# Work before the first gather put in another order: weight requests, squares, modulation sums and layer 1's row

**Profile.** How to read it: one execution, slowest core, us unless ns; L and a number is a source line. 1 busy time by engine, 2 the same in 40 slices (tenths; PEclk the granted TensorE clock), 3 DMA queues, 4 the chain that set the end, 5 groups by cost and what they waited for, 6 DMA issues and landing times. The chain is left out here.

```text
span 3412.9 us, 29507 instructions
## 1 busy us (share of the span) xinstructions
PE 2747.1 (80%) x8444; PEld 1521.8 (45%) x8444; DVE 2353.9 (69%) x5519; ACT 1149.7 (34%) x3390; POOL 1154.8 (34%) x1085
## 2 busy tenths in 40 slices
PE   3898798799888779767899779886889877777776
PEld 2576444255555337444444337444445322222222
DVE  6675778867779955677688855796588954445444
ACT  1132233367423232542223322672233322322222
POOL 0010144422233233234444433343444433333332
PEclk9896899998899889868999989787999999999999
DMA  7684599987899899889999999999999999999997
GB/s 258 251 301 136 205 418 420 416 294 259 320 380 372 328 374 405 332 342 400 415 419 404 415 389 407 349 375 340 414 418 415 411 406 422 413 421 405 422 421 326
DMA packets 266715, 1247.25 MB, mean 365 GB/s; under 512 B 20117, under 2 KB 106533, under 8 KB 135351
## 3 DMA queue, kind: packets, MB, share of 16 engines
q0 software_dynamic: 156064, 1106.97, 80.8%
q1 hardware_dynamic: 110482, 138.36, 11.4%
q10 hardware_dynamic: 8, 0.06, 0.0%
HBM read 1243.18 MB, written 7.36 MB: 366 GB/s over the span
## 5 line engine op out<-in xcount | busy, mean ns | idle before, releaser
L1550 PE MATMUL psum<-space 128*128 128x512 f32 x3456 | 1718.4, 637 | 397.0 <-ACT space L1593 358.4
L1677 POOL DMA_INDIRECT space<-in_peer_uv,expert x1024 | 1122.1, 1096 | 1958.8 <-PE psum L1550 1414.6
L1620 DVE CUSTOM_DVE_ANT_0 space<-space,h 128x1024 f32<-128x1024 f32 x1024 | 1249.2, 1223 | 751.3 <-DMA space<-in_peer_uv,expert 711.1
L1550 PEld LDWEIGHTS psum<-space 128*128 128x128 f32 x3456 | 662.4, 201 | 1217.3 <-issue 587.7
L1582 ACT ACTIVATE space<-space 128x2 f32<-128x2 f32 x512 | 103.9, 203 | 1582.4 <-DVE space L1620 1580.9
L700 PE MATMUL psum<-space 128*128 128x256 f32 (+2 forms) x1584 | 379.5, 398 | 79.6 <-DMA space<-in_w_out_c 32.9
L700 PEld LDWEIGHTS psum<-space 128*128 128x128 f32 x1584 | 311.9, 199 | 153.8 <-issue 78.9
L1593 ACT ACTIVATE space<-ident,space 128x128 f32<-128x128 f32 x864 | 298.5, 387 | 2.7 <-PE psum L1550 1.7
L1226 PE MATMUL psum<-space 128*128 128x256 f32 x1024 | 268.6, 390 | 10.0 <-DVEq L566 7.5
L1226 PEld LDWEIGHTS psum<-space 128*128 128x128 f32 x1024 | 200.2, 197 | 146.4 <-issue 118.3
L1585 ACT ACTIVATE space<-space,gate 128x1 f32<-128x1 f32 x1024 | 245.6, 287 | 16.8
(11 more groups left out here) (177 smaller groups left out, 1818.5 us busy)
## 6 DMA issues: line engine op xcount, KB each, us to landing
space<-in_peer_w_q SPq DMA_DIRECT2D x32, 1024.0 KB, 20.2
space<-in_ada_w SPq DMA_DIRECT2D x12, 2048.0 KB, 15.7
space<-in_ada_w POOLq DMA_DIRECT2D x24, 1024.0 KB, 5.7
space<-in_w_in_c SPq DMA_DIRECT2D x24, 1024.0 KB, 20.5
space<-in_peer_uv,expert POOLq DMA_INDIRECT x1024, 10.1
space<-in_w_out_ab SPq DMA_DIRECT2D x8, 1024.0 KB, 8.5
space<-skewed SPq DMA_DIRECT2D x32, 256.0 KB, 6.3
space<-in_w_out_c SPq DMA_DIRECT2D x8, 1024.0 KB, 24.8
```

The source lines that it names most:

```text
L1550: last = nc.tensor.matmul(b.bank[part][:, :], b.diag2[:, n % DIAGS, :], b.pairs[:, p % PAIRS, 1, part * BANK:(part + 1) * BANK], start=(p ...
L1620: dve.tensor_tensor_reduce(out=row, in0=row, in1=b.h[:, tile(q), :], scale=1.0, scalar=0.0, op0=ALU.mult, op1=ALU.add, accum_out=b.dots2[: ...
L1677: pool.indirect_dma_start(out=b.pair_rows[q % PAIRS], out_offset=None, in_=ins["peer_uv"], in_offset=bass.IndirectOffsetOnAxis(ap=b.expert ...
```

**Starting point.**

| | us |
|---|---|
| median of 3 runs | 3417.99 (3413.17 to 3449.45) |
| profiled execution | 3414.66, span 3412.9 |
| first gather issued | 393.69 |
| TensorE / VectorE / ScalarE busy in the span | 80% / 69% / 34% |
| granted TensorE clock, mean | 0.919 |
| granted clock, 275 to 290 us | 0.50 |

**Computes.**

```python
cond = jax.nn.silu(c)
for l in range(DEPTH):
    mod = cond @ ada_w[l] + ada_b[l]
    sh_m, sc_m, g_m, sh_f, sc_f, g_f = jnp.split(mod[:, None, :], 6, axis=-1)
    h = rms_norm(x, norm_mix_g[l]) * (1.0 + sc_m) + sh_m
    y = mixer_ab(h, w_in_ab, ...) if l % 2 == 0 else mixer_c(h, w_in_c, ...)
    x = x + g_m * y
    h = rms_norm(x, norm_ffn_g[l]) * (1.0 + sc_f) + sh_f
    x = x + g_f * peer_ffn(h, peer_w_q[l], peer_sub_keys[l], peer_u[l], peer_v[l])
return rms_norm(x, final_norm_g)

# mixer_ab: proj = h @ w_in -> q_lat, kv_lat, k_pe, bq, bk, bv; normed latents give q and kv;
#           softmax attention of 8 heads, differential attention of 8 heads, merged @ w_out
# peer_ffn: q = h @ w_q; top 16 of 128 scores in each half; top 16 of the 256 pairs; gelu(u . h) * gate; sum of v
```

**Modification.**

- Opening: `x` is loaded ahead of the third chunk of `ada_w`; ScalarE squares all four tiles and takes the roots; of the fourth chunk VectorE adds up only the first half of the depth, and TensorE takes the second half as matmuls with `c_exp` spread over columns.
- The projection's part is `early`, so that its weights and the chunks of `ada_w` beside it are requested when the gather stage begins. The two norms that used the squares no longer compute them.
- The part of the modulation sums is gone; the eight sums are matmuls at the head of the latents' part, and ScalarE copies six of them.
- GpSimd loads layer 1's chunks when the last piece of layer 0 has been used, and in another order. VectorE takes two steps of them at each tick of the latent heads and one at each tick up to the end of the attention. Half 1's projection starts 12 ticks into the head transposes.
- Layer 1's row is added up in 12 ticks of the transposes and the output projection (one matmul and one or two VectorE steps each), no longer in the choice.

```diff
-            load_chunk(sp, 2)
...
+            sp.dma_start(b.x[:, :, :], ins["x"][0].rearrange("(t p) d -> p t d", p=P)).then_inc(s_x_in, 16)
+            load_chunk(sp, 2)
...
             for g, pairs in enumerate(modulation_sums(b, 0, EARLY)):
+                if g == final:
+                    pe.wait_ge(landed[g % ADA_SLOTS], 16 * (g // ADA_SLOTS + 1))
+                    for k in range(KD // 2, KD):
+                        nc.tensor.matmul(b.bank[g][:, :], b.c_exp[:, k:k + 1].to_broadcast([P, P]),
+                                         b.ada_slots[g % ADA_SLOTS][:, k, :], start=(k == KD // 2), stop=False)
...
+            for t in range(T):
+                act.activation(b.h[:, t, :], b.x[:, t, :], ACT.Square, accum_out=b.ss[:, FIRST_SS[t]:FIRST_SS[t] + 1]
+                               ).then_inc(s_squared, 1)
...
-                        lambda eng, steps, g, bank: copy_out(eng, dst[g], bank), early=half > 0, beside=beside)
+                        lambda eng, steps, g, bank: copy_out(eng, dst[g], bank), early=True, beside=beside)
...
     def pe_program(pe):
+        for g, n in enumerate(summed):
+            if g >= 6:
+                pe.wait_ge(s_sum_emptied, g - 5)
+            ((lhsT, rhs),) = modulation_sums(b, n, n + 1)[0]
+            nc.tensor.matmul(banks[g % 6][:, :], lhsT, rhs, start=True, stop=True).then_inc(s_sum_filled, 1)
...
-            if second is not None and n < 6 * D // BANK:
-                second.add_up(pe, n)
...
-                if latents < taken < ticks_in(lead):
+                if between < taken < attended:
                     next(project, None)
...
+                if head_normed <= taken < head_normed + 6 * D // BANK:
+                    second.add_up(pe, taken - head_normed)
...
-                if latents < taken < ticks_in(lead):
+                if latents < taken < attended:
                     next(beside, None)
+                if latents < taken < headed:
+                    next(beside, None)
...
+                if head_normed <= taken < head_normed + 6 * D // BANK:
+                    second.finish(dve, taken - head_normed, row_steps)
...
-            pool.wait_ge(gate, GATED * 3)
+            pool.wait_ge(modulation.used, len(modulation.chunks))
...
-                for i in range(2 * n - 2, 2 * n):
+                for i in range(loaded, 2 * n + 7):
```

More of the change, by code:

```diff
@@ L65 @@
 AHEAD = 2
+FIRST_SS = (0, 1, 30, 31)
 SLOTS = 3
@@ L149, in opening_stage @@
         (s_c_in, s_pos_in, s_lam_in, s_rest_in, s_row_in, s_gains_in, s_x_in, s_zeroed, s_pool_step, s_freq, s_dve_step, s_exp_c,
-         s_arg, s_lam_sum, s_lam_exp, s_used, s_filled) = stack.sems(
+         s_arg, s_lam_sum, s_lam_exp, s_used, s_filled, s_squared) = stack.sems(
             "opening", "c_in", "pos_in", "lam_in", "rest_in", "row_in", "gains_in", "x_in", "zeroed", "pool_step", "freq",
-            "dve_step", "exp_c", "arg", "lam_sum", "lam_exp", "used", "filled")
+            "dve_step", "exp_c", "arg", "lam_sum", "lam_exp", "used", "filled", "squared")
         landed = [stack.sem(f"opening_landed{i}") for i in range(ADA_SLOTS)]
@@ L167, in _ @@
             load_chunk(sp, 1)
+            sp.dma_start(b.x[:, :, :], ins["x"][0].rearrange("(t p) d -> p t d", p=P)).then_inc(s_x_in, 16)
             load_chunk(sp, 2)
-            for i, gain in enumerate(("norm_mix_g", "norm_ffn_g")):
-                sp.dma_start(b.gains[:, i, :], ins[gain][0].partition_broadcast(P)).then_inc(s_gains_in, 16)
+            sp.dma_start(b.gains[:, 0, :], ins["norm_mix_g"][0].partition_broadcast(P)).then_inc(s_gains_in, 16)
+            sp.wait_ge(s_used, 1)
+            load_chunk(sp, 3)
+            sp.dma_start(b.gains[:, 1, :], ins["norm_ffn_g"][0].partition_broadcast(P)).then_inc(s_gains_in, 16)
             sp.dma_start(b.g_q[:, :], ins["mla_q_norm_g"][0].partition_broadcast(P)).then_inc(s_rest_in, 16)
@@ L173, in _ @@
             sp.dma_start(b.g_head[:, :], ins["diff_head_norm_g"][0].partition_broadcast(P)).then_inc(s_rest_in, 16)
[L174 to L177, removed]
+            sp.wait_ge(s_gains_in, 2 * 16)
         @block.gpsimd
@@ L201, in _ @@
             pe.wait_ge(s_pool_step, 4)
+            pe.wait_ge(s_dve_step, 3)
+            final = EARLY - 1
             for g, pairs in enumerate(modulation_sums(b, 0, EARLY)):
+                if g == final:
[3 more added lines that the diff above has]
+                                         b.ada_slots[g % ADA_SLOTS][:, k, :], start=(k == KD // 2), stop=False)
                 pe.wait_ge(s_used, g + 1)
                 for lhsT, rhs in pairs:
-                    last = nc.tensor.matmul(b.bank[g][:, :], lhsT, rhs, start=True, stop=True)
+                    last = nc.tensor.matmul(b.bank[g][:, :], lhsT, rhs, start=(g != final), stop=True)
                 last.then_inc(s_filled, 1)
@@ L216, in _ @@
             act.activation(b.cos[:, :, :], b.rope_c[:, :, :], ACT.Sin)
+            act.wait_ge(s_pool_step, 3)
+            act.wait_ge(s_x_in, 16)
+            for t in range(T):
+                act.activation(b.h[:, t, :], b.x[:, t, :], ACT.Square, accum_out=b.ss[:, FIRST_SS[t]:FIRST_SS[t] + 1]
+                               ).then_inc(s_squared, 1)
+            act.wait_ge(s_squared, T)
+            for first in (FIRST_SS[0], FIRST_SS[2]):
+                act.activation(b.std[:, first:first + 2], b.ss[:, first:first + 2], ACT.Sqrt, bias=b.eps[:, :], scale=1.0 / D)
         @block.vector
@@ L276, in _ @@
                 dve.wait_ge(landed[n % ADA_SLOTS], 16 * (n // ADA_SLOTS + 1))
-                add_chunk(b, dve, steps, n, b.ada_slots[n % ADA_SLOTS]).then_inc(s_used, 1)
+                add_chunk(b, dve, steps, n, b.ada_slots[n % ADA_SLOTS], KD // 2 if n == EARLY - 1 else KD).then_inc(s_used, 1)
             dve.wait_ge(s_gains_in, 2 * 16)
@@ L284, in _, with add_chunk @@
             dve.tensor_scalar(b.g_head[:, :], b.g_head[:, :], 1.0 - LAMBDA_INIT, None, ALU.mult)
-def add_chunk(b, dve, steps, n, weights):
+def add_chunk(b, dve, steps, n, weights, upto=KD):
     part, half = divmod(n, 2)
     dst = b.mod[:, part, half * BANK:(half + 1) * BANK]
-    for k in range(KD):
+    for k in range(upto):
         last = dve.scalar_tensor_tensor(out=dst, in0=weights[:, k, :], scalar=b.c_exp[:, k:k + 1], in1=dst, op0=ALU.mult,
                                         op1=ALU.add)
-        if k < KD - 1:
+        if k < upto - 1:
             steps.mark(last)
@@ L384, in add_up @@
             pe.wait_ge(self.row_done, n - 1)
-        self.nc.tensor.matmul(self.b.bank[6 + n % 2][0:1, :], self.b.ones[:, :], self.b.second[:, n * BANK:(n + 1) * BANK],
+        self.nc.tensor.matmul(self.b.bank[n % 2][0:1, :], self.b.ones[:, :], self.b.second[:, n * BANK:(n + 1) * BANK],
                               start=True, stop=True).then_inc(self.row_filled, 1)
@@ L394, in finish @@
         dve.wait_ge(self.row_filled, n + 1)
-        last = dve.tensor_tensor(dst, b.bank[6 + n % 2][0:1, :], dst, ALU.add)
+        last = dve.tensor_tensor(dst, b.bank[n % 2][0:1, :], dst, ALU.add)
         if part in (1, 4):
@@ L415, in __init__ @@
         self.nc, self.ins, self.b, self.gain, self.shift = nc, ins, b, gain, shift
-        (self.squared, self.std, self.step, self.h_ready, self.turned, self.copied, self.filled, self.emptied) = st.sems(
-            "ahead", "squared", "std", "step", "h_ready", "turned", "copied", "filled", "emptied")
+        (self.step, self.h_ready, self.turned, self.copied, self.filled, self.emptied) = st.sems(
+            "ahead", "step", "h_ready", "turned", "copied", "filled", "emptied")
         self.landed = [st.sem(f"ahead_landed{i}") for i in range(2)]
@@ L428, in load @@
         pool.dma_start(self.b.ahead_slots[n % 2][:, :, 0:hi - lo], w[:, :, lo:hi]).then_inc(self.landed[n % 2], 16)
[L430 to L435, removed]
     def normalise(self, dve):
         b, steps = self.b, Steps(dve, self.step)
-        dve.wait_ge(self.std, 1)
         steps.mark(dve.reciprocal(b.rstd[:, 30:32], b.std[:, 30:32]))
@@ L574, in __init__ @@
         self.norm = st.sems(f"{name}_norm", "squared", "std", "dve_step", "h_ready", "filled")
-        self.norms = 0
+        self.norms, self.measured = 0, 0
         self.product = st.sems(f"{name}_product", "filled", "act_emptied", "dve_emptied", "dve_step")
@@ L592, in __init__ @@
         self.halves = 0
+        self.sums = st.sems(f"{name}_sums", "filled", "emptied")
         self.head_norms = 0
@@ L606, in steps, with norm_part @@
         return self.counted.setdefault(sem.name, Steps(eng, sem))
-def norm_part(nc, b, kit, half, shift, gain, x_ready=None, rows_ready=None):
+def norm_part(nc, b, kit, half, shift, gain, x_ready=None, rows_ready=None, prepared=False):
     s_squared, s_std, s_dve_step, s_h_ready, s_filled = kit.norm
-    use = kit.norms
+    use, measured = kit.norms, kit.measured
     kit.norms += 1
+    if not prepared:
+        kit.measured += 1
     tiles = half_tiles(half)
@@ L618, in act_program @@
```

(77 more changed lines are left out.)

**Outcome.** The kernel now needs 0.62% less time.

| | before | after |
|---|---|---|
| median of 20 executions, us | 3415.87 | 3392.35 |
| lowest to highest, us | 3401.72 to 3449.45 | 3377.09 to 3414.45 |
| profiled execution, us (span) | 3414.66 (3412.9) | 3399.53 (3397.7) |
| first gather issued, us | 393.69 | 370.93 |
| granted TensorE clock, mean | 0.919 | 0.923 |

The ratio of the times is 0.9938, with a 95% interval of 0.9922 to 0.9955. On 3,416 us that is 21 us, 15 to 27. The forecast was 38 us. Single executions of one kernel differ by 35 us and more, so what a part costs is read from the traces. The lead is the stretch up to the first gather; in one trace of each kernel it became 22.8 us shorter, which lies inside the interval.

A forecast was written before the change was run, and what follows sets the result against it. Before the first gather, each part waits until TensorE, VectorE and ScalarE have all ended the one before; after it, gathers run the kernel. Terms -16 -8 -4 +3 +8 -21 = -38 us gave 3,380 us, range 3,366 to 3,394.

The forecast's parts named there:

- the 3,000 us of gathers: After the first gather: gathers run the kernel, so these 3,000 us were left alone, with no change booked.
- The opening taken as even: Opening: x travels ahead of two weight chunks, but the last chunk's sum is halved on VectorE; taken as even.
- The projection, forecast to gain 16 us: First normalisation and projection: ScalarE wait shrinks, 7.88 us weight wait goes, TensorE ends near 114 us against VectorE's 130.4.
- Sums beside the latents, forecast to gain 8 us: Sums and latents: beside the latents' squares and rope, 11 us instead of 19; gain 8 us.
- Latent heads and head transposes, forecast to gain 4 us: Projection starts later; VectorE takes more of layer 1's chunks, each delayed by its 5.5 us load; gain 4 us.
- Attention, forecast to lose 3 us: Attention: the projection fills it to its end, and three leftover steps drain there; loss 3 us.
- Transposes and output projection, forecast to lose 8 us: Twelve sums of about 0.9 us join TensorE's transposes and its full 30 us output stretch; loss 8 us.
- Choice, forecast to gain 21 us: Choice: first maximum waits only for the first query and scores, near 356 us on the old scale; gain 21 us.
- The way to end slower that the forecast feared: Attention and output: TensorE's clock at 0.50 beside the projection and through the output with its sums; about 3,450 us.

**Why the prediction had the sign and not the size.**

**The main cause of the gain.** The lead before the first gather is a chain of parts, and it became 22.8 us shorter (first gather at 370.93 us instead of 393.69). The largest piece is the early request for the weights of the input projection and for the chunks of `ada_w` beside it: with that one flag changed in the kernel before, the first gather came at 379.73 us, 14.0 us earlier. The second is that the eight sums of layer 0's modulation now run beside the latents: undone in the changed kernel, it cost 7.2 us. The third, and small, is the move of the sums of layer 1's modulation row out of the choice of experts into the transposes and the output projection: undone, it cost 3.0 us (4.0 counted from the latent heads on). Each measured by itself, the three make 24.2 us, so together they account for the 22.8. The forecast left the 3,000 us of gathers alone, and the measured times bear that out as far as they can tell: the ratio of 0.9938 is 21 us, with an interval of 15 to 27.

**The opening taken as even: right.** VectorE's last step of it starts at 42.97 us instead of 42.75. Its first step of the next stage stands at 44.0 us instead of 47.6, since ScalarE's squares are no longer waited for (0.86 us instead of 4.63).

**The projection, forecast to gain 16 us: 13.3.** The forecast let TensorE's stream of 7.2 us a chunk end near 114 us and set that against VectorE's end before, 130.4 us. TensorE's stream did end at 112.7 us. But the part ends with the slower of the two, and VectorE, which is paced by transfers, ended at 117.1: it waits about 1.65 us for each of the last chunks of `ada_w`, and one comes each 7.93 us. A chunk of weights with its chunk of `ada_w` is 3,072 KB, so this is 397 GB/s, and the profile shows 393 to 397 GB/s from 65 to 101 us. The Trainium skill, "DMA: Bandwidth & Descriptors", section "Bandwidth", lists 425 GB/s for one transfer of 16 MB and 341 for one of 1 MB, both issued from GpSimd. The stream here, issued from SyncE in pieces of 1 and 2 MB, lies between. For the same reason the squares gave this stretch nothing: without them, and with the same early request, it ended at 116.7 us.

**Sums beside the latents, forecast to gain 8 us: 8.4.** Right in size and, for 7.5 us of it, by the mechanism: with the sums in a part of their own the latent heads started 18.3 us after them instead of 10.8. The other 0.9 us is the sums' own time, 9.32 us instead of 10.18 before the change.

**Latent heads and head transposes, forecast to gain 4 us: 1.8.** VectorE takes 42 accumulation steps of layer 1's row here where it took 34, and each chunk's next load is asked for only when the chunk has been used. In the changed kernel TensorE waits for VectorE, 9.74 us ahead of the transposes and 5.45 us ahead of the attention (3.09 before the change). That these steps ate the missing 2.2 us is my reading of the rows; no run isolates it.

**Attention, forecast to lose 3 us: 5.1.** It grew from 96.3 to 101.4 us. The leftover steps that the forecast named are there: after the last head's result VectorE still takes three of them, then waits 1.40 us for ScalarE, which issues the row's loads, so that the head norm starts 3.9 us after that result instead of 1.1. That is 2.8 us. The other 2.3 us I put down to the projection of the other half, which now fills the attention and for which the forecast had nothing of its own. Four ticks with it take 8.13 us, late in the attention of the changed kernel. Before the change the projection was done at 259 us; the eight ticks around and after that took 6.30 and 6.59 us for four, and later ones, at half clock, 7.92. With the early request alone, and so with the old schedule, the attention still took 96.2 us; that the difference lies in these ticks is read from the rows and was not isolated.

**Transposes and output projection, forecast to lose 8 us: 10.4.** Twelve sums at the forecast's own price of about 0.9 us are 10.8 us, and it booked 8 without a reason for the difference. The output projection grew by 6.0 us, for its seven sums. The transposes grew by 4.4 for their four: TensorE comes to them from the head norm's pause with its clock granted at 0.50 (1.2 GHz), and there two of the four sums take 1.86 us each instead of 1.02. The granted clock was 0.54 from 278 to 286 us, 0.50 to 292 us, 0.96 to 296 us and 1.00 after that. The Trainium skill, "TensorE: Matmul & The Clock Gate", section "What's actually happening", describes this: throttled is the default, and activity releases it. The trace agrees. With the twelve sums left out, the first gather was 11.6 us earlier.

**Choice, forecast to gain 21 us: 15.0. This is the step that failed most.** That the first maximum would wait only for the first head's query and scores was right; the length of that work was not. The forecast had the first maximum follow the choice's start by about 4.5 us, enough for 16 instructions of 0.224 us for the query, and the scores. It follows by 10.8: 44 instructions of 128x256 take 9.76 us, then come the scores. The kernel's 16 matmuls for the query of one head appear as 32 instructions, 7.2 us, and three ticks of the next head stand ahead of the scores, 2.7 us more. The profile before the change said so. Its page counts 1,024 such instructions, and they belong to 32 heads (8 heads, two halves, two layers):

```profile
L1226 PE MATMUL psum<-space 128*128 128x256 f32 x1024 | 268.6, 390 | 10.0 <-DVEq L566 7.5
```

Its timeline of TensorE has eleven groups of four of them ahead of the first scores:

```profile
351.85 1.13 PE L1226 MATMUL psum<-space 128*128 128x256 f32 x4 [0.71 <-ACTq L566]
352.91 1.02 PE L385 MATMUL psum<-space,ones 128*1 128x512 f32 x2
...
371.95 1.13 PE L1226 MATMUL psum<-space 128*128 128x256 f32 x4
372.92 1.05 PE L1238 MATMUL psum<-space 128*128 128x128 f32 x8
```

The old order hid the slip, as there the row's sums were interleaved one with each group, and I took away nearly the whole time from the first of them to the maximum. The Trainium skill, "FP8 and Floating Point Precision", section "TensorE Precision Notes", says that a true fp32 matmul is four passes through the array. Four passes of 256 columns at 2.4 GHz are 0.43 us, an estimate by that page. The trace agrees, with two instructions of 0.224 us for each matmul of the kernel.

The parts' errors are 2.7, -0.4, 2.2, 2.1, 2.4 and 6.0 us: together 15, the distance from 38 to 23. The way to end slower that the forecast feared, TensorE at half clock through attention and output, did not come: the clock was granted at 1.00 through the attention from 193 us on and in the output projection.

**What to carry to other kernels.**

Where parts follow each other behind a common gate, look first for requests that are held back by the gate though their buffers are free: here one flag was worth 14 us, more than half of what a long change gained. Where two engines share a part, forecast the end of each and take the later one: here TensorE was done at 112.7 us and VectorE at 117.1. Work moved out of a dependent chain is not free where it lands; price it with TensorE's clock at that place, and put it where the engine waits anyway. When work is taken away from in front of a consumer, count from the rows what else stands there (here 32 instructions for one head's query, two for each fp32 matmul, and 12 of the next head) before its whole length is booked as gain.

**What the runs showed of the hardware that was not expected.**

- TensorE's granted clock fell within the attention of the kernel before although the engine was shown busy all the time: 1.00 from 233 to 260 us, 0.55 from 260 to 290. The side work, half 1's projection with its 128x256 matmuls, had ended at 259 us, and the clock fell at 263 us, while transposes, scores and 64-column products went on. With the early request alone all this is 14 us earlier: the projection ended at 245 us, and the clock fell at 249. With the projection beside the attention to its end, the changed kernel kept 1.00, as did the three variants of it that were run. (Columns: stretch, length, busy TensorE, weight loads, VectorE, ScalarE and GpSimd with counts, clock, DMA share, GB/s.)

```profile
233.00:260.00 27.00, 27.00 (x143) 18.96 (x141) 20.46 (x75) 11.54 (x45) 3.01 (x4) 1.00 0.44 140
260.00:290.00 30.00, 30.00 (x108) 21.91 (x107) 23.03 (x90) 13.59 (x52) 3.00 (x4) 0.55 0.44 146
```

```profile
240.00:271.00 31.00, 31.00 (x161) 21.69 (x160) 23.34 (x85) 12.38 (x49) 3.90 (x5) 1.00 0.52 170
```

The first block is the kernel before, the second the changed one. So busy shares do not tell whether the clock holds; the granted clock has to be read beside them. What it is about the projection that kept the clock up was not isolated.

- A stretch that is paced by transfers hides several microseconds on the engines: with the squares left in place and the normalisation 3.4 us later than in the changed kernel, the projection ended at 116.7 us instead of 117.1.
